# A hybrid decoder block with expert retrieval: the table that deals stages over the stream of expert steps is written anew

## The chip, the cores and the metric

The kernel runs on one core of a Trainium2 chip. The metric is the device time of one execution in microseconds. Work is spread over five instruction streams: TensorE (PE, with its weight loads PEld), VectorE (DVE), ScalarE (ACT), GpSimd (POOL, which here only issues gathers) and SyncE (SP, which only issues loads), and 16 DMA engines that all queues share.

## The reference

One decoder layer for 1024 tokens of width 1024, all in float32. Cut to what matters:

```python
h    = rmsnorm(x, ln1_w)
proj = h @ w_in                                   # 1024 x 3592: retention q,k,v,gate; delta-rule q,k,v,gate; a,b
y_r  = groupnorm(retention(rope(q), rope(k), v)) * silu(gate)          # 4 heads, in chunks of 128 tokens
y_g  = rmsnorm(gated_delta_rule(silu(conv(q,k,v)), decay, beta)) * silu(gate)   # 4 heads, chunks of 128
x    = x + concat(y_r, y_g) @ w_out
h2   = rmsnorm(x, ln2_w)
for each block of 128 tokens:                     # PEER
    q       = h2 @ peer_wq                        # 8 heads, two halves of 128
    s       = q . sub_keys                        # 128 scores for each half
    s1, s2  = top16 of each half;  best, pos = top16 of the 16 x 16 sums
    ids     = 128 experts for each token, gate = softmax(best)
    act     = gelu(u_tab[ids] . h2)               # 128 dot products for each token
    x      += sum over the 128 of (gate * act) * v_tab[ids]
y    = rmsnorm(x, lnf_w)
```

## The kernel before

The sequence is cut into 8 chunks of 128 tokens. For each chunk three kinds of work are done:

- **The stream of expert steps.** A chunk has 64 steps (`PAIRS`), 512 in all. In a step POOL issues two gathers (L466), each of 128 rows of 8 KB of the table that holds u and v side by side, into a ring of ten buffers `uv` (`RING`), so at most five steps are ahead. DVE multiplies the u half with `h2` and sums (L1229, two of them), ACT makes the gelu and two diagonal matrices (L894, L898, L904), and PE multiplies the v half by them into two PSUM banks (L500, four products written, eight matmuls in the trace). When PE has done a step, its two ring buffers are free and POOL may issue the gathers of the step five later.
- **The search** (`route`): the last query projections, the scores, and on DVE the top-16 search of a chunk in three groups of heads, each ending with its `ids` (L1595). POOL waits for the first group's `ids` before it issues the chunk's first gather. In the stretch of a search also lie, for three of the chunks, the **input projections** of what comes next: 28 products of 1024 x 256 weights for two chunks together (kinds "first" and "second": the weights are loaded once and used for both, `actT` and `actT_ahead`, L560 and L552).
- **The mixer** (`mix`): retention and delta rule of the next chunk, its output projection and its first two query projections.

All weights come in blocks of 1 MB through two buffers `wbuf`, issued by SP in a fixed order; a block's load waits until the block two before it has been used.

Each engine runs one list of instructions in order. What decides the order is how the stages are dealt over the stream: `window(n)` says between which two steps of the stream the search of chunk n lies, and the mixer of chunk n+1 fills the gap to the next window. Inside a stage each engine calls `upto(place)` at given fractions of it (`PIECES` are the shares of a mixer's 38 or so pieces), and `upto` puts in all the expert steps (turns) that lie before that place. So a longer window means more expert turns between the same pieces of search and projection:

```python
WINDOW = {"first": (16, 14), "second": (12, 8), None: (12, 8)}
    if n < 3:
        return ((-3, 22), (55, 83), (118, 138))[n]
    before, after = WINDOW[KIND[n + 1] if n + 1 < NCH else None]
    return PAIRS * n - before, PAIRS * n + after
```

PSUM has eight banks: two hold the running sums of the current chunk, the other six (`queue`) are taken in turn by everything else; each is given back together with the event that frees it, and `take` waits for that event.

## Time and profile before

| | |
|---|---|
| median of 3 runs | 3090.31 us (3090.22 to 3093.61) |
| the profiled execution: its own time | 3089.09 us |
| the profiled execution: span of its records | 3087.1 us |
| PE, DVE, ACT, POOL busy | 77%, 68%, 38%, 38% |
| moved by DMA | 1265.79 MB, 410 GB/s over the span |
| granted TensorE clock, mean | 0.882 of 2.4 GHz |

The busy shares say which engine has the most work over the whole span, not which one sets the pace of a stage. The rate of the DMA engines in short stretches is the more useful reading here, since no engine is busy throughout. In the rows below, `uv` is the ring of expert rows, `wbuf` the two weight buffers, `bank` a PSUM bank, `ids` the indices that the search hands to POOL. A step of the stream is eight L500 matmuls or two L1229 instructions.

### The profile page before, as it was taken

The page shows a single profiled execution, that of the slowest core. Times are in us where ns is not written, and L with a number is a line of the kernel's source. Part 1 is how long each engine was busy: PE and PEld are TensorE (multiplying, and loading weights), DVE is VectorE, ACT ScalarE, POOL GpSimd, SP SyncE. Part 2 cuts the span into 40 slices and gives each one's busy share as a digit, 9 for nine tenths or more (in the row PEclk, how much of TensorE's full clock was granted, in tenths as well). Part 3 has the DMA queues.
Part 4 walks back from the last instruction along what each step waited for, and adds up shares of the span by engine and source line. Part 5 has one row for each costly group of instructions (what it writes and reads, how often), then busy time and mean ns, then how long its engine had stood idle before and what let it go on. Part 6 is the DMA issues. An engine that isn't in the chain of part 4 may idle for free.

```text
span 3087.1 us, 36424 instructions
## 1 busy us (share of the span) xinstructions
PE 2369.2 (77%) x12400; PEld 1363.4 (44%) x12400; DVE 2086.2 (68%) x5601; ACT 1177.5 (38%) x3457; POOL 1168.8 (38%) x1030
## 2 busy tenths in 40 slices
PE   8876787997875787997886588799787567865655
PEld 7753355763551345663452144575345124531111
DVE  5476855758569854767748974666855986497454
ACT  2243443334434432445323533434443343233222
POOL 0032442234433542334433453333533454334443
PEclk9998898998997898998897788899889789987677
DMA  8399999999999999999999999999999999999998
GB/s 355 142 410 426 427 426 397 406 398 420 427 426 423 412 426 426 418 406 427 426 427 425 406 425 427 426 410 419 427 426 426 426 407 427 426 420 427 427 427 347
DMA packets 178890, 1265.79 MB, mean 410 GB/s; under 512 B 21648, under 2 KB 21904, under 8 KB 26256
## 3 DMA queue, kind: packets, MB, share of 16 engines
q0 software_dynamic: 147456, 1073.81, 83.2%
q1 hardware_dynamic: 28368, 183.72, 14.3%
q10 hardware_dynamic: 2880, 5.94, 0.5%
q8 instruction: 98, 1.61, 0.2%
q14 instruction: 88, 0.72, 0.1%
HBM read 1259.19 MB, written 4.19 MB: 409 GB/s over the span
## 4 chain that ended last, share of the span: by engine, by line
PE 38%; DMA 27%; DVE 23%; ACT 7%; issue 3%; POOL 1%; ACTq 0%; POOLq 0%; DVEq 0%
DMA uv<-uv_tab,ids 20%; PE bank L500 13%; DVE uv L1229 11%; PE bank L560 9%; PE bank L552 8%; DMA wbuf<-w 6%; PE bank L567 3%; DVE area L1286 2%; ACT diag L904 2%; DVE area L1531 1%; POOL uv L466 1%; DVE area L1527 1%; PE bank L527 1%; PE bank L582 1%; DVE arena L1587 1%
## 5 line engine op out<-in xcount | busy, mean ns | idle before, releaser
L466 POOL DMA_INDIRECT uv<-uv_tab,ids x1024 | 1168.2, 1141 | 1888.7 <-PE bank L500 1536.3
L1229 DVE CUSTOM_DVE_ANT_0 uv<-uv,h 128x1024 f32<-128x1024 f32 x1024 | 1236.9, 1224 | 726.0 <-DMA uv<-uv_tab,ids 719.7
L500 PE MATMUL bank<-uv,diag 128*64 128x512 f32 x4096 | 1184.5, 711 | 507.7 <-ACT diag L904 507.3
L500 PEld LDWEIGHTS bank<-uv,diag 128*64 128x64 f32 x4096 | 287.3, 155 | 1169.4 <-ACT diag L904 733.6
L898 ACT ACTIVATE gelu<-dots 128x2 f32<-128x2 f32 x512 | 104.2, 204 | 1328.5 <-DVE dots L1229 1327.7
L560 PE MATMUL bank<-actT,wbuf 128*128 128x128 f32 x2688 | 339.5, 288 | 36.3 <-DMA wbuf<-w 31.4
L560 PEld LDWEIGHTS bank<-actT,wbuf 128*128 128x128 f32 x2688 | 327.3, 203 | 85.8 <-issue 72.1
L904 ACT ACTIVATE diag<-gated,gelu 128x64 f32<-128x64 f32 x1024 | 300.7, 340 | 59.6 <-ACT gelu L898 1.6
L894 ACT ACTIVATE gated<-smalls,gate 128x64 f32<-128x64 f32 x1024 | 294.3, 336 | 12.4 <-DVE acc L1240 12.4
L552 PE MATMUL bank<-wbuf,actT 128*128 128x256 f32 x960 | 226.7, 390 | 20.5 <-DMA wbuf<-w 18.5
L552 PEld LDWEIGHTS bank<-wbuf,actT 128*128 128x128 f32 x960 | 181.4, 193 | 91.8 <-issue 47.8
L567 PEld LDWEIGHTS bank<-arena 128*128 128x128 f32 x1016 | 126.7, 199 | 62.0 <-issue 48.2
L567 PE MATMUL bank<-arena 128*128 128x128 f32 x1016 | 140.4, 291 | 3.8 <-DVE arena L1430 2.4
L898 ACT ACT_TABLE_LOAD x92 | 118.0, 1283 | 1.6
L1531 DVE FIND_INDEX8 area<-area,arena 128x8 uint32<-128x128 f32 (+1 forms) x384 | 100.5, 280 | 0.0
L617 PE MATMUL bank<-keys_sb,arena 128*128 128x128 f32 x256 | 47.3, 340 | 65.7 <-ACT arena L933 64.7
L552 PE MATMUL bank<-wbuf,actT_ahead 128*128 128x256 f32 x384 | 88.7, 384 | 0.0
L1527 DVE MAX8 area<-arena 128x8 f32<-128x128 f32 (+1 forms) x384 | 81.9, 275 | 6.3 <-ACT arena L1145 4.6
L1229 DVE DVE_READ_ACCUMULATOR2_ANT dots<- 128x1 f32 x1024 | 84.4, 82 | 0.0
L1286 DVE SCALAR_TENSOR_TENSOR area<-conv_in,conv_w,area 128x128 f32<-128x128 f32 x288 | 82.2, 348 | 2.5
L552 PEld LDWEIGHTS bank<-wbuf,actT_ahead 128*128 128x128 f32 x384 | 71.5, 190 | 23.6 <-issue 14.6
L617 PEld LDWEIGHTS bank<-keys_sb,arena 128*128 128x128 f32 x256 | 39.8, 237 | 90.3 <-ACT arena L933 77.5
(235 smaller groups left out, 1910.5 us busy)
## 6 DMA issues: line engine op xcount, KB each, us to landing
wbuf<-w SPq DMA_DIRECT2D x146, 1024.0 KB, 9.3
uv<-w SPq DMA_DIRECT2D x20, 1024.0 KB, 17.2
uv<-uv_tab,ids POOLq DMA_INDIRECT x1024, 14.7
acc<-x SPq DMA_DIRECT2D x8, 512.0 KB, 14.0
y<-acc ACTq DMA_DIRECT2D x14, 256.0 KB, 9.2
rowbuf<-x SPq DMA_DIRECT2D x5, 512.0 KB, 12.8
actT_ahead<-x SPq DMA_DIRECT2D x3, 512.0 KB, 18.7
keys_sb<-keysT ACTq DMA_DIRECT2D x1, 1024.0 KB, 14.2
```

The lines of the kernel that those rows point to most:

```text
L466: nc.gpsimd.indirect_dma_start(out=uv[i % RING][:, :, :].rearrange("p z d -> p (z d)"), out_offset=None, in_=uv_tab, in_offset=bass.Indire ...
L500: done = mm(sums[s // PAIRS][z][64 * j:64 * j + 64, :], diag[:, i % DIAGS, :], uv[i % RING][:, 1, 512 * z:512 * z + 512], start=False, sto ...
L552: last = mm(b[:, WB * half_:WB * half_ + WB], src[:, k, :], wb[:, k, :], start=(k == 0), stop=(k == KT - 1))
L560: last = mm(b[:, o:o + P], wb[:, k, P * i:P * i + P], src[:, k, :], start=(k == 0), stop=(k == KT - 1))
L567: last = mm(b[:, P * h:P * h + P], lhs[:, h, :], rhs[:, h, :], start=True, stop=True)
L894: made = A(gated[:, step % 2, j, :], stack, ACT.Copy, scale=gate[n % 2][:, j, pair:pair + 1])
L898: A(gelu[:, step % 2, :], dots[:, d0:d0 + 2], ACT.Gelu).then_inc(S["gelu"], 1)
L904: made = A(diag[:, (2 * step + j) % DIAGS, :], gated[:, step % 2, j, :], ACT.Copy, scale=gelu[:, step % 2, j:j + 1])
L1229: V.tensor_tensor_reduce(out=u, in0=u, in1=h2[n % 2][:, j, :], scale=1.0, scalar=0.0, op0=ALU.mult, op1=ALU.add, accum_out=dots[:, i % DOT ...
L1286: last = V.scalar_tensor_tensor(dst, src, conv_w[:, i, j:j + 1], dst, ALU.mult, ALU.add)
L1527: last = V.max(vals(t)[:, o:o + 8], src(t))
L1531: last = V.max_index(index(t)[:, o:o + 8], vals(t)[:, o:o + 8], src(t))
```

## The change

The rule of windows is replaced by a table of stages with the step at which each one ends. Worked out from both, the steps of the stream that each stage takes:

| stage | before | after |
|---|---|---|
| mixer 1 | 22 to 55 (33) | 22 to 52 (30) |
| search 1, with the inputs of chunks 2 and 3 | 55 to 83 (28) | 52 to 86 (34) |
| mixer 2 | 83 to 118 (35) | 86 to 117 (31) |
| search 2 | 118 to 138 (20) | 117 to 139 (22) |
| mixer 3 | 138 to 176 (38) | 139 to 172 (33) |
| search 3, with the inputs of chunks 4 and 5 | 176 to 206 (30) | 172 to 208 (36) |
| mixer 4 | 206 to 244 (38) | 208 to 242 (34) |
| search 4 | 244 to 264 (20) | 242 to 264 (22) |
| mixer 5 | 264 to 304 (40) | 264 to 300 (36) |
| search 5, with the inputs of chunks 6 and 7 | 304 to 334 (30) | 300 to 336 (36) |
| mixer 6 | 334 to 372 (38) | 336 to 371 (35) |
| search 6 | 372 to 392 (20) | 371 to 393 (22) |
| mixer 7 | 392 to 436 (44) | 393 to 432 (39) |
| search 7 | 436 to 456 (20) | 432 to 454 (22) |

`lead(n)` keeps the start of the input projections at a fixed number of steps after the start of their search (0.29 of 30 steps, not 0.29 of the longer stage), so that the projections get what a longer search adds. The two PSUM banks with the finished sums of a chunk go back into the rotation six steps after the chunk's end rather than at it (`SUMS_FREE`), and `take` passes over a bank that only a later instruction of the same chunk can free (`HELD`). The semaphore of the loads of `x` into `acc` becomes two. The diff also adds code for chunks whose output and query projections are made two at a time, but the list of such chunks, `JOINT`, is empty, so none of that code makes an instruction. No instruction of the computation is added or taken away, and the orders in which SP and POOL issue their transfers are the same rows as before.

```diff
+SUMS_FREE = 6
+HELD = {"NT": ("kT", "qk", "beta_row", "vT"), "attn": ("beta_row", "vT"), "ret_norm": ("Q3", "R3", "P4")}
+JOINT = ()
...
-WINDOW = {"first": (16, 14), "second": (12, 8), None: (12, 8)}
-def window(n):
...
+STAGES = [("route", -1, -1), ("mix", 0, -3), ("route", 0, 22), ("mix", 1, 52), ("route", 1, 86), ("mix", 2, 117),
+          ("route", 2, 139), ("mix", 3, 172), ("route", 3, 208), ("mix", 4, 242), ("route", 4, 264), ("mix", 5, 300),
+          ("route", 5, 336), ("mix", 6, 371), ("route", 6, 393), ("mix", 7, 432), ("route", 7, 454)]
...
+def lead(n):
+    if n < 2:
+        return 1
+    return (20 if n - 1 in JOINT else 30) / length(n - 1)
...
-                first = 0.25 if n < 2 else 0.29
+                first = 0.25 if n < 2 else 0.29 * lead(n)
...
+                if s % PAIRS == SUMS_FREE and s > PAIRS:
                     queue.extend((sums[-2][j], ("y_out", s // PAIRS - 1, j)) for j in range(2))
...
-                free, freed = queue.pop(0)
+                at_ = next(i for i, (_, e) in enumerate(queue) if e is None or e[1] != n or name not in HELD.get(e[0], ()))
+                free, freed = queue.pop(at_)
```

Three places show how the rows move.

On DVE, the last rows of the search for the first group of heads of chunk 1, up to the `ids` that POOL waits for. The number in `uv` is the ring buffer, so one L1229 (L1417 after the change) with its number is one half of a step. Before:

```order
L1229 ISA uv1,dots<-uv1,h2_0 128x1024
L1229 ISA uv2,dots<-uv2,h2_0 128x1024
L1589 TENSOR_REDUCE area<-arena 128x32
L1584 TENSOR_TENSOR arena<-area,iota_f 128x512
L1587 TENSOR_TENSOR arena<-arena,area 128x512
L1229 ISA uv3,dots<-uv3,h2_0 128x1024
L1501 RECIPROCAL st<-st 128x1 x2
L1229 ISA uv4,dots<-uv4,h2_0 128x1024
L1595 SCALAR_TENSOR_TENSOR ids1<-area 64x16 x4
```

And after the change:

```order
L1417 ISA uv8,dots<-uv8,h2_0 128x1024
L1715 RECIPROCAL st<-st 128x1 x2
L1805 TENSOR_REDUCE area<-arena 128x32
L1417 ISA uv9,dots<-uv9,h2_0 128x1024
L1800 TENSOR_TENSOR arena<-area,iota_f 128x512
L1803 TENSOR_TENSOR arena<-arena,area 128x512
L1417 ISA uv0,dots<-uv0,h2_0 128x1024
L1417 ISA uv1,dots<-uv1,h2_0 128x1024
L1811 SCALAR_TENSOR_TENSOR ids1<-area 64x16 x4
```

The `ids` stand behind half-step 121 (buffer `uv1`) and no longer behind half-step 124 (`uv4`): three gathers' worth of stream earlier.

On PE, in the input projections for chunks 4 and 5 (L552, after the change L633, is one product of one chunk; L500, after the change L580, is one step). Before:

```order
L552 MATMUL bank<-wbuf,actT 128x256 x8
L552 MATMUL bank<-wbuf,actT_ahead 128x256 x8
L500 MATMUL bank<-uv,diag 64x512 x4
L552 MATMUL bank<-wbuf,actT 128x256 x8
L500 MATMUL bank<-uv,diag 64x512 x4
L552 MATMUL bank<-wbuf,actT_ahead 128x256 x8
```

And after the change:

```order
L633 MATMUL bank<-wbuf,actT 128x256 x8
L633 MATMUL bank<-wbuf,actT_ahead 128x256 x8
L580 MATMUL bank<-uv,diag 64x512 x4
L633 MATMUL bank<-wbuf,actT 128x256 x8
L580 MATMUL bank<-uv,diag 64x512 x4
L633 MATMUL bank<-wbuf,actT_ahead 128x256 x8
L580 MATMUL bank<-uv,diag 64x512 x4
L633 MATMUL bank<-wbuf,actT 128x256 x8
L580 MATMUL bank<-uv,diag 64x512 x4
```

Before, two products without a step between them come about every third product; after, they are the exception. Counted over the whole projection, 18 steps lie among the 28 products for chunks 2 and 3 and 19 among those of each later pair; after, 23, 25 and 25.

On PE, in the mixer of chunk 3, from the state's update over the transposes of the mixed rows (L527, after the change L608) to the first block of the output projection. Before:

```order
L567 MATMUL bank<-area,rowbuf 128x128 x4
L500 MATMUL bank<-uv,diag 64x512 x4
L527 MATMUL bank<-tab,rowbuf 128x128 x8
L500 MATMUL bank<-uv,diag 64x512 x4
L552 MATMUL bank<-wbuf,actT 128x256 x8
```

And after the change:

```order
L648 MATMUL bank<-area,rowbuf 128x128 x4
L580 MATMUL bank<-uv,diag 64x512 x8
L608 MATMUL bank<-tab,rowbuf 128x128 x8
L633 MATMUL bank<-wbuf,actT 128x256 x8
L580 MATMUL bank<-uv,diag 64x512 x4
```

The product now follows the transposes, and what ACT has to copy between them, without a step of the stream in between.

## Rows read from the trace of the kernel before

**Rows 1.** The page: DMA rate in 40 slices, total, gather queue, weight blocks.

```profile
GB/s 355 142 410 426 427 426 397 406 398 420 427 426 423 412 426 426 418 406 427 426 427 425 406 425 427 426 410 419 427 426 426 426 407 427 426 420 427 427 427 347
DMA packets 178890, 1265.79 MB, mean 410 GB/s; under 512 B 21648, under 2 KB 21904, under 8 KB 26256
...
q0 software_dynamic: 147456, 1073.81, 83.2%
...
wbuf<-w SPq DMA_DIRECT2D x146, 1024.0 KB, 9.3
```

**Rows 2.** Stretches: length, busy PE, PEld, DVE, ACT, POOL; clock; DMA share; GB/s.

```profile
0.00:200.00 200.00, 166.25 (x1127) 140.09 (x1128) 110.96 (x387) 66.96 (x150) 23.28 (x29) 0.95 0.71 284
...
525.00:537.00 12.00, 3.30 (x10) 0.77 (x8) 8.38 (x35) 11.59 (x24) 3.43 (x4) 0.68 0.66 257
...
549.00:696.00 147.00, 142.36 (x805) 102.17 (x804) 92.64 (x281) 50.20 (x135) 42.92 (x40) 0.99 0.99 401
...
1000.00:1015.00 15.00, 9.47 (x30) 2.85 (x32) 14.72 (x44) 8.22 (x23) 5.93 (x6) 0.73 0.92 356
...
1272.00:1412.00 140.00, 135.36 (x746) 94.60 (x744) 90.33 (x264) 52.63 (x143) 44.34 (x40) 0.99 1.00 411
...
1725.00:1745.00 20.00, 7.30 (x26) 2.25 (x28) 19.62 (x57) 13.04 (x31) 8.01 (x8) 0.73 0.91 358
...
2020.00:2152.00 132.00, 127.36 (x690) 89.16 (x690) 86.23 (x257) 50.81 (x137) 43.17 (x38) 0.98 1.01 414
...
2465.00:2485.00 20.00, 7.76 (x26) 2.28 (x28) 19.62 (x56) 12.92 (x31) 7.56 (x8) 0.75 0.88 351
...
2760.00:2780.00 20.00, 13.05 (x36) 3.34 (x36) 19.79 (x81) 5.07 (x20) 8.59 (x7) 0.80 0.99 401
...
3050.00:3088.00 38.00, 17.47 (x54) 3.72 (x50) 15.20 (x27) 10.15 (x35) 4.04 (x4) 0.77 0.61 255
```

**Rows 3.** TensorE by line and shape, 549 to 690 us: count, busy us, mean ns.

```profile
L500 PE MATMUL bank<-uv,diag 128*64 128x512 f32 x154 | 37.9, 611 | 0.0
...
L552 PE MATMUL bank<-wbuf,actT 128*128 128x256 f32 x128 | 29.5, 383 | 0.0
L560 PE MATMUL bank<-actT,wbuf 128*128 128x128 f32 x192 | 23.2, 280 | 0.0
...
L493 PE MATMUL bank<-acc,tab 128*128 128x512 f32 x4 | 1.9, 594 | 0.0
```

**Rows 4.** Waits, 549 to 690 us: us in total, times, longest.

```profile
POOL uv L466 <- PE bank L500: 96.8, 20, 7.3
```

**Rows 5.** Timeline of GpSimd, 505 to 536 us: start, length.

```profile
511.03 0.93 POOL L466 DMA_INDIRECT uv<-uv_tab,ids  x1 [0.30 <-issue]
532.66 0.94 POOL L466 DMA_INDIRECT uv<-uv_tab,ids  x1 [20.69 <-DVE ids L1595]
```

**Rows 6.** Timeline of VectorE: half-step 121 of the stream.

```profile
520.58 1.23 DVE L1229 CUSTOM_DVE_ANT_0 uv<-uv,h 128x1024 f32<-128x1024 f32 x1
```

**Rows 7.** Stages whole, columns as in Rows 2: mixers 1, 2, 3 and search 4.

```profile
307.00:486.50 179.50, 145.45 (x816) 85.01 (x814) 121.92 (x279) 74.88 (x221) 76.58 (x66) 0.93 1.01 427
...
696.00:880.20 184.20, 150.67 (x832) 88.68 (x830) 122.10 (x268) 76.38 (x230) 81.09 (x70) 0.92 1.01 424
...
1002.70:1201.10 198.40, 160.37 (x858) 90.89 (x854) 132.79 (x299) 81.12 (x245) 87.37 (x76) 0.90 1.00 421
...
1614.50:1734.20 119.70, 69.35 (x311) 27.09 (x309) 107.45 (x361) 47.86 (x135) 46.08 (x40) 0.76 1.01 424
```

**Rows 8.** Timeline at the end of search 4, 1712 to 1748 us.

```profile
1731.58 6.71 PE L500 MATMUL bank<-uv,diag 128*64 128x512 f32 x24 [7.20 <-ACT diag L904]
...
1735.14 0.94 POOL L466 DMA_INDIRECT uv<-uv_tab,ids  x1 [8.23 <-PE bank L500]
```

**Rows 9.** Waits in mixer 1, 307 to 486.5 us.

```profile
DVE uv L1229 <- DMA uv<-uv_tab,ids: 36.1, 19, 3.7
```

**Rows 10.** L500 alone in mixer 3: length, PE busy, PEld busy, clock, DMA.

```profile
1002.70:1201.10 198.40, 83.48 (x308) 20.71 (x304) 0.90 1.00 421
```

More of the change, by code:

```diff
@@ L112, in uses_of @@
     return uses + rep
-KINDS = ("start", "alone", "first", "second")
+KINDS = tuple(dict.fromkeys(key(n) for n in range(NCH)))
 USES = {kind: uses_of(kind) for kind in KINDS}
@@ L867, in route @@
                     rest_of_queries(at)
+                elif key(n) == "first'":
+                    steps = iter(range(1, 9))
+                    for j in (2, 3):
+                        next_joint_queries(n + 1, j, lambda: at(next(steps) / length(n)))
+                    at(9 / length(n))
+                    banks = [take(n + 1, "s3" + mark) for mark in ("-", "")]
+                    for a in range(2):
+                        joint_scores(n + a, 3, banks[a])
+                    replicate(n + 1, "-")
+                elif n in JOINT:
+                    replicate(n, "", actT_ahead)
                 elif n > 0:
@@ L969, in inputs @@
                     act.wait_ge(first_in, 16 * N_FIRST)
[L970 removed]
+                first = 0.25 if n < 2 else 0.29 * lead(n)
                 at(first - 0.02)
```

281 lines of the change are left out of this document (221 added, 60 removed).

## The prediction

> **What bounds the kernel now.** I began with the page's line of DMA rates, because no engine is busy throughout. From the sixth of the 40 slices on it reads 426 or 427 GB/s again and again, with dips to 397 to 420, and never more [rows 1]. So 427 GB/s is what the transfers reach here, and the kernel is held by them wherever the rate stands there. All 1265.79 MB at 427 GB/s take 2964.4 us. The span is 3087.1 us, so 122.7 us are lost to stretches in which the transfers ran below that rate, and only these can be won back.
>
> Next I cut the span at the dips and asked for each stretch's rate [rows 2]. A stretch's loss is its length times (427 - rate)/427:
>
> - start, 0 to 200 us, 284 GB/s: 67.0 us. Its stages keep their places up to step 22.
> - end, 3050 to 3088, 255 GB/s: 15.3 us. Here nothing is left to load.
> - **A**, 525 to 537, 257 GB/s: 4.8 us.
> - **B**, the three joint input projections, at 401, 411 and 414 GB/s: 147 x 26/427 = 9.0, 140 x 16/427 = 5.2 and 132 x 13/427 = 4.0, together 18.2 us.
> - **C**, the ends of the searches of chunks 2, 4, 6 and 7: 2.5, 3.2, 3.6 and 1.2, together 10.5 us.
> - the rest, spread thin over all else: 122.7 less these, 6.9 us.
>
> Then I looked for who is late in A, B and C. In A it is the search: POOL issued a gather at 511.03 and the next at 532.66, after 20.69 us of waiting for `ids` [rows 5]. In B it is TensorE: it is busy 142.36 of 147 us, and POOL waits 96.8 us for the steps of L500 that free the ring [rows 2, 4]. In C it is VectorE: busy 14.72 of 15, 19.62 of 20 us [rows 2], and at the end of search 4 TensorE waits 7.20 us for ACT's diagonals, which hang on VectorE's dots, and POOL 8.23 us for TensorE [rows 8].
>
> A and C end on engines with work to spare elsewhere: the mixers hold the transfers at 421 to 427 GB/s with TensorE busy 81% to 82% [rows 7].
>
> **The change part by part.** The units: a step is two gathers. 1024 gathers move 1073.81 MB [rows 1], so a step is 2.097 MB or 4.91 us of transfer, a weight block of 1024 KB 2.46 us. TensorE's part of a step is eight of the 154 L500 records of 37.9 us, 1.97 us [rows 3]. VectorE's is twice 1.23 us, 2.5 us [rows 6]. All of this is moved, none added: the same gathers and blocks are issued in the same order on POOL and SP, so neither queue is passed by anything.
>
> *A, first `ids` of chunk 1.* They stand behind half-step 121 and not 124. In the trace half-step 121 ran at 520.58 us [rows 6]; the `ids` follow within 2 us, so POOL can issue at about 523 rather than 532.66. The transfers fell away only after 525 us [rows 2], as five steps were in the ring. I take the whole 4.8 us; the bounds are 0 and 4.8.
>
> *B, joint projections.* The 28 products are 12 of L560 and 16 of L552. Each line has a second group for the other chunk like the one shown, so the products and L493 take 2 x (29.5 + 23.2) + 1.9 = 107.3 us [rows 3]. Before, for chunks 2 and 3, with 18 steps among them: TensorE 107.3 + 18 x 1.97 = 142.8, transfers 18 x 4.91 + 14 x 2.46 = 122.8. TensorE is 20 us behind and 9.0 us were lost, so the ring and the stretches around cover some 11 us. For the later pairs (19 steps): 144.7 against 127.7, 17 behind, 5.2 and 4.0 lost. After: 23 steps, 152.6 against 147.4; 25 steps, 156.6 against 157.2. TensorE is then 5 us behind once and level twice, less than was covered before. I take 17.2 of the 18.2 us as won; the bounds are 0 and 18.2.
>
> *C, searches of 20 steps that become 22.* In search 4 VectorE worked 107.45 of 119.7 us [rows 7], and its transfers (20 steps and the four blocks of two query projections) need 98.2 + 9.8 = 108: its work alone fills the stage, and its waits make it late. Two steps more bring 9.8 us of transfer and 5 us of VectorE, a margin of 4.8 us. The mixer behind it opens with the convolutions, half a step tighter than before, which takes back (4.91 - 2.5)/2 = 1.2. The net 3.6 us stands against stalls of 1.2 to 3.6. I take 7 of 10.5, since it is so close; the bounds are 0 and 10.5.
>
> *The price: mixers of 30 to 39 steps for 33 to 44.* They give up 3, 4, 5, 4, 4, 3 and 5, 28 steps in all. Where the transfers hold the pace, a mixer shrinks by 4.91 us a step: mixer 1 from 179.5 to 165, mixer 2 from 184.2 to 165, mixer 3 from 198.4 to 174 [rows 7]. TensorE's own work falls by 1.97 to 2.2 a step, so it would be busy 139 of 165, 142 of 165, 150 of 174: 84% to 86%. No mixer shown has run so tight. What speaks for it is mixer 1: the tightest now, at 427 GB/s, and VectorE still waits 36.1 us there for rows that have not come [rows 9]; three steps fewer take 3 x (4.91 - 2.5) = 7 us of that. Mixers 3 to 7 keep at least the 33 steps that mixer 1 has now. The cost is bounded by 0 and by 28 x 4.91 = 137 us, nothing saved at all. I take 4 us, near mixer 1's zero, for 1 and 2, which go below what was shown. If that cover is gone, PE's late steps hold POOL, as in B.
>
> *The banks.* Four rather than six rotate for six steps after a chunk's end. Only the joint projections take banks then, two for each four products; the other pair has four products of 3.7 us [rows 3] to be emptied in. Cost 0; without that cover it is a wait of PE inside B, which its bound holds.
>
> Sum, against the profiled execution's own 3089.1 us: - 4.8 - 17.2 - 7 + 4 = - 25, so 3064. The median of the runs is 1.2 us above that execution: **3065 us**.
>
> **The rivals.** *The clock eats B.* Projections with a step between nearly all products are thinner work for TensorE. In B the granted clock is 0.98 to 0.99, nearly all at 2.4 GHz [rows 2]; in mixer 3 it is 0.90, a fifth of the time at 1.2 GHz, and a step there costs 83.48/38.5 = 2.17 us and not 1.97 [rows 7, 10]. A tenth dearer, B's TensorE time would be 168 and 172 against 147 and 157 of transfer, as far behind as now, and B gives nothing: 3089.1 - 4.8 - 7 + 4 + 1.2 = 3082. Against it: TensorE is needed for all of the stretch, so it has hardly an idle moment. The Trainium skill (TensorE: Matmul & The Clock Gate, Loop structure matters more than you think) warns that matmuls with waits between them run on the slow clock and advises to keep them back to back. By that rule the old order with its pairs of products would be the better one; this trace agrees so far that the clock is higher in B than in the mixers.
>
> *The mixers do not shrink.* A mixer is a chain through PE, DVE and ACT with a hop at almost every piece. If the chain cannot be done in less than mixer 1's 179.5 us, mixers 1, 2 and 3 are over their new transfer times by 14.5, 14.5 and 5.5: 35 us lost with POOL waiting for PE there. Stages that end late also hand VectorE's lateness to the searches, so C is not won: 3089.1 - 22 + 35 + 1.2 = 3103, slower. With a chain of 175 us it is even (10 + 10 + 1 against 22); from about 178 us it decides. For it: the pieces without a step between them, as in mixer 3's opening of the output projection. Against it: VectorE's 36.1 us of waiting for data in mixer 1 [rows 9], which is no chain.
>
> *It does not do what it says.* In B the DMA share stands at 0.99 to 1.01 [rows 2]: if those engines are busy and only slower there, spreading cannot help, and the gains of A and C (12) meet mixers that cost as much: 3090. Against it: POOL's 96.8 us on PE [rows 4].
>
> **How the numbers follow.** The forecast has 0.70, with 3054 (everything won, nothing paid, some of the 6.9 too) to 3076 of its own; the clock 0.10 at 3082; the mixers 0.12 at 3103; no effect 0.08 at 3090. The range of 3054 to 3085 holds the first two, 0.80, and leaves out the other two. A difference of 0.2%, 6 us, is about what a measurement of this kernel can tell from no change. Faster: 0.70 + 0.10 = 0.80; same: 0.08; slower: 0.12.
>
> **What the changed profile would show.** A: POOL's wait for `ids` near 520 us gone or under 10 us, no stretch under 380 GB/s there. B: above 420 GB/s with PE no longer at 97%, VectorE waiting for rows; a clock of 0.9 and the old rate would be the clock. C: stalls at the ends of searches 2, 4 and 6 under half. Mixers 1 and 2 near 165 us at 420 GB/s or more; mixers as long as before, with dips inside them, would make the prediction wrong.

## The result: 9 us faster where 25 were forecast

| | before | after |
|---|---|---|
| median | 3090.61 us (3090.16 to 3093.84, 7 runs) | 3081.80 us (3079.45 to 3084.45, 7 runs) |
| the profiled execution: its own time, its span | 3089.09, 3087.1 us | 3079.45, 3077.5 us |
| ratio | | 0.9968 (95% interval 0.9958 to 0.9978) |

On the chips of the experiments the kernel before takes 3093.4 to 3095.5 us. On one of them the changed kernel came to 3084.8 us against 3093.7, a ratio of 0.9969 (0.9958 to 0.9981): the same 9 us. The sign and the range of the forecast held, its size did not. That the time lies at the 3082 of the rival *the clock eats B* is luck: that rival wins C and nothing in B, and here most of B was won and nothing in C, as the losses by place show.

The page of the changed kernel has this line of DMA rates in 40 slices, to be held against [rows 1]:

```profile
GB/s 350 145 407 426 417 427 425 425 427 419 426 426 420 416 417 425 403 426 426 424 425 427 413 426 424 424 425 426 413 426 421 425 415 422 427 418 420 427 427 340
```

The deep dips are fewer, but there are more slices at 413 to 424. The stretches of [rows 2] and [rows 7], in the changed kernel (length, busy PE, PEld, DVE, ACT, POOL, clock, DMA share, GB/s; first the `ids` of chunk 1, then the three joint projections, mixers 1 to 3, and three ends of short searches):

```profile
520.00:535.00 15.00, 13.85 (x95) 9.42 (x95) 14.01 (x55) 8.31 (x35) 6.88 (x6) 1.00 1.01 427
540.00:700.00 160.00, 146.46 (x784) 97.11 (x780) 103.79 (x304) 58.24 (x161) 57.50 (x52) 0.98 1.01 426
1240.00:1400.00 160.00, 153.35 (x849) 104.01 (x848) 100.73 (x290) 56.74 (x158) 58.10 (x54) 0.99 1.00 415
1960.00:2130.00 170.00, 161.98 (x905) 108.00 (x902) 108.12 (x316) 62.94 (x189) 64.28 (x56) 0.99 1.01 425
303.00:466.00 163.00, 130.59 (x710) 75.28 (x710) 115.18 (x262) 72.67 (x210) 67.66 (x58) 0.92 1.01 422
701.00:860.00 159.00, 127.92 (x702) 75.08 (x702) 110.56 (x248) 68.93 (x206) 63.65 (x56) 0.92 1.00 423
989.00:1165.00 176.00, 139.46 (x734) 78.95 (x734) 122.66 (x275) 76.87 (x225) 68.60 (x63) 0.90 1.00 415
1000.00:1015.00 15.00, 12.09 (x60) 5.79 (x62) 14.83 (x47) 10.01 (x24) 5.65 (x7) 0.89 0.98 382
1720.00:1740.00 20.00, 15.17 (x70) 6.57 (x68) 19.62 (x59) 12.34 (x29) 8.74 (x9) 0.87 0.99 400
2465.00:2485.00 20.00, 15.13 (x58) 5.47 (x54) 19.62 (x57) 12.34 (x29) 7.69 (x9) 0.81 0.95 386
```

The place of the `ids` and the first joint projection now run at 427 and 426 GB/s; the second stays at 415, below the 420 that the prediction asked for. The stretches of the mixers run at 422, 423 and 415 GB/s where those of [rows 7] had 427, 424 and 421. The ends of the searches still dip, with VectorE busy throughout, as before: 1.6, 1.3 and 1.9 us are lost in the three shown, for 2.5, 3.2 and 3.6.

These mixer stretches are not cut at the same steps as [rows 7], which go by TensorE. From their first step to the first one behind them, mixers 1 to 3 took 180.8, 185.5 and 199.7 us on TensorE before and take 174.5, 181.5 and 185.5 now: 6, 4 and 14 us less, where 14.5, 19 and 24 were forecast. On VectorE they went from 179.5, 202.4 and 200.8 to 164.4, 170.0 and 176.7. So TensorE comes out of these mixers later than VectorE: it starts the first step behind them 18.5, 19.9 and 17.2 us after VectorE, where it was 9.6, 6.8 and 7.3. That is most of what the ring covers, five steps or 24.6 us at 4.91, but little is lost there yet: 0.3 us in steps 104 to 134, around the end of mixer 2.

GpSimd's timeline at the place of [rows 5] (start, length, idle time and what ended it) has no wait for `ids` left; its longest wait there is for TensorE:

```profile
517.43 0.94 POOL L545 DMA_INDIRECT uv<-uv_tab,ids  x1 [8.72 <-PE bank L580]
...
523.60 0.94 POOL L545 DMA_INDIRECT uv<-uv_tab,ids  x1 [3.99 <-PE bank L580]
```

VectorE waits more for rows in the first joint projection than it did when TensorE held the ring, though it waited before too. GpSimd's wait for TensorE hardly fell, from 96.8 to 91.2 us, so it does not tell the two cases apart (waits: total, times, longest; before, 549 to 690 us, then the changed kernel, 540 to 690 us):

```profile
DVE uv L1229 <- DMA uv<-uv_tab,ids: 37.4, 23, 3.3
```

```profile
POOL uv L545 <- PE bank L580: 91.2, 24, 7.0
...
DVE uv L1417 <- DMA uv<-uv_tab,ids: 53.6, 34, 3.0
```

**The losses by place.** I cut each trace into slices of 5 us, took (427 - rate)/427 x 5 as the loss of each slice from the transfers' own records, and sorted the slices by the step that VectorE had reached, so that kernels with other tables can be compared place by place. A second trace of the kernel before and two more of the changed schedule (one of them the run e4, in which only the banks differ) come from the experiments below. All numbers in us:

| place (steps) | before | again | after | again | e4 |
|---|---|---|---|---|---|
| search 1 with the first `ids` (50 to 88) | 15.3 | 15.6 | 0.6 | 0.7 | 0.6 |
| joint projections in search 3 (180 to 210) | 5.4 | 6.3 | 4.6 | 3.1 | 2.8 |
| joint projections in search 5 (310 to 338) | 4.2 | 5.7 | 0.8 | 6.7 | 1.4 |
| C: ends of searches 2, 4, 6, 7 and the openings behind them (about 134 to 150, 261 to 275, 388 to 402, 442 to 458) | 12.1 | 12.7 | 9.3 | 12.7 | 13.9 |
| openings of mixers 1 and 2 (27 to 50, 88 to 104) | 0.6 | 0.4 | 3.4 | 4.4 | 4.3 |
| all else in the mixers | 2.4 | 3.8 | 9.9 | 6.1 | 9.5 |
| rest, from step 10 on | 1.4 | 1.2 | 1.8 | 2.1 | 1.2 |
| sum | 41.4 | 45.7 | 30.3 | 35.7 | 33.8 |

The means go from 43.6 to 33.3: 10.3 won between the start and the tail (from step 505 on). Of this the start takes back 1.0 (67.0 and 67.9 before, 67.2, 69.4 and 68.7 after) and the tail 2.2 (14.4 and 14.9 before, 15.5, 17.6 and 17.3 after), so these traces lie 7 us apart on the mean, where the medians lie 9 apart. Start and tail scatter as such: over all twenty traces of this case, whose stages there hardly differ, they lose 67.0 to 72.3 and 13.9 to 17.6 us. Two things stand out. The 15 us of search 1 are gone in every trace. And of what was to be won in C nothing is, while the mixers lose 9 us more.

### The profile page after: what moved, and what is told of

It is laid out like the page before. It is cut to its first block, busy times and chain, and to the rows that moved or that the text cites. A ratio compares the mean times of both kernels' runs of the same rounds, so it can differ in the third digit from the quotient of the medians.

```text
span 3077.5 us, 36445 instructions
## 1 busy us (share of the span) xinstructions
PE 2353.2 (76%) x12400; PEld 1352.1 (44%) x12400; DVE 2084.6 (68%) x5601; ACT 1181.0 (38%) x3458; POOL 1162.0 (38%) x1030
## 2 busy tenths in 40 slices
DMA packets 178890, 1265.79 MB, mean 411 GB/s; under 512 B 21648, under 2 KB 21904, under 8 KB 26256
## 3 DMA queue, kind: packets, MB, share of 16 engines
q1 hardware_dynamic: 28368, 183.72, 14.4%
HBM read 1259.19 MB, written 4.19 MB: 411 GB/s over the span
## 4 chain that ended last, share of the span: by engine, by line
PE 35%; DMA 30%; DVE 22%; ACT 8%; issue 4%; POOL 1%; ACTq 0%; POOLq 0%; DVEq 0%
DMA uv<-uv_tab,ids 23%; PE bank L580 12%; DVE uv L1417 10%; PE bank L641 9%; DMA wbuf<-w 7%; PE bank L633 7%; PE bank L648 2%; DVE area L1500 2%; ACT diag L1033 2%; POOL uv L545 1%; ACT actT L1068 1%; DVE area L1745 1%; PE bank L663 1%; DVE area L1741 1%; PE bank L608 1%
## 5 line engine op out<-in xcount | busy, mean ns | idle before, releaser
L1417 DVE CUSTOM_DVE_ANT_0 uv<-uv,h 128x1024 f32<-128x1024 f32 x1024 | 1237.3, 1223 | 733.1 <-DMA uv<-uv_tab,ids 726.3
L580 PE MATMUL bank<-uv,diag 128*64 128x512 f32 x4096 | 1167.1, 701 | 519.1 <-ACT diag L1033 518.3
L580 PEld LDWEIGHTS bank<-uv,diag 128*64 128x64 f32 x4096 | 283.2, 153 | 1172.2 <-ACT diag L1033 743.7
L641 PE MATMUL bank<-actT,wbuf 128*128 128x128 f32 x2688 | 337.7, 287 | 39.4 <-DMA wbuf<-w 32.6
L641 PEld LDWEIGHTS bank<-actT,wbuf 128*128 128x128 f32 x2688 | 324.7, 201 | 86.6 <-issue 67.9
L633 PE MATMUL bank<-wbuf,actT 128*128 128x256 f32 x960 | 227.1, 390 | 27.5 <-DMA wbuf<-w 22.4
L633 PEld LDWEIGHTS bank<-wbuf,actT 128*128 128x128 f32 x960 | 180.5, 193 | 98.7 <-issue 49.7
L633 PE MATMUL bank<-wbuf,actT_ahead 128*128 128x256 f32 x384 | 89.8, 387 | 0.0
L633 PEld LDWEIGHTS bank<-wbuf,actT_ahead 128*128 128x128 f32 x384 | 71.8, 191 | 26.9 <-issue 17.8
L1417 DVE DVE_READ_ACCUMULATOR2_ANT dots<- 128x1 f32 x1024 | 83.5, 82 | 0.0
L641 PEld LDWEIGHTS bank<-actT_ahead,wbuf 128*128 128x128 f32 x576 | 65.7, 192 | 13.8 <-issue 13.8
## 6 DMA issues: line engine op xcount, KB each, us to landing
acc<-x SPq DMA_DIRECT2D x8, 512.0 KB, 13.8
```

The costliest lines, as they stand in the source:

```text
L580: done = mm(sums[s // PAIRS][z][64 * j:64 * j + 64, :], diag[:, i % DIAGS, :], uv[i % RING][:, 1, 512 * z:512 * z + 512], start=False, sto ...
L633: last = mm(b[:, WB * half_:WB * half_ + WB], src[:, k, :], wb[:, k, :], start=(k == 0), stop=(k == KT - 1))
L641: last = mm(b[:, o:o + P], wb[:, k, P * i:P * i + P], src[:, k, :], start=(k == 0), stop=(k == KT - 1))
L1417: V.tensor_tensor_reduce(out=u, in0=u, in1=h2[n % 2][:, j, :], scale=1.0, scalar=0.0, op0=ALU.mult, op1=ALU.add, accum_out=dots[:, i % DOT ...
```

## The experiments

Each ratio is to the kernel before, run beside it on the same chip, with its 95% interval; each trace is of one execution. The theories were these. Theory 1: A and B came as forecast, and the price is in the mixers, first thought to be in their openings, then in their length. Theory 2: the price is VectorE's work at a search's end and in the opening behind it. Theory 3: a longer short search gains, and the tighter opening behind it takes it back. Theory 4: the price is a hole in TensorE's steps, that is, a place in a mixer where the first product of the output projection follows the transposes without a step between. Each had a rival, told with its run.

**e1, more steps for the openings.** The first eight pieces of a mixer times 1.25.

```diff
-MIXED = ([2, 2.3, 1.7, 1, 1.6, 1.2, 2, 1.5]
+MIXED = ([2.5, 2.875, 2.125, 1.25, 2.0, 1.5, 2.5, 1.875]
```

> The changed kernel with the first eight pieces of every mixer (gates, convolutions, decays, delta-rule set-up) weighted 1.25 times, so that a mixer of 33 steps gives them 13.3 steps again, as 38 steps did, and its later pieces get fewer. Theory 1, that the shorter mixers lose time in their openings, where the chain over VectorE, ScalarE and TensorE is slower than the transfers: the dips near the openings of mixers 1, 2, 3, 5, 6 and 7 (about 12 us of lost transfer in all) shrink to under half, and the time falls by 5 to 8 us against the changed kernel, to 3074 to 3077. Rival, that a shortened mixer is short of time as a whole: the dips move to its later pieces, time within 3 us of 3082.

Measured: 3087.52 us, ratio 0.9982 (0.9973 to 0.9991). The openings were cured (C 3.9, openings of mixers 1 and 2 1.7), and the loss stood elsewhere: 13.1 in the rest of the mixers, 3.3 in search 1, 7.9 in search 5. The openings are where the stalls showed, not what set their sum. Search 5, with its 7.9 us, also scatters by itself, as is shown below.

**e2, e3: the joint searches alone, the short searches alone.** From the table before, e2 takes 52 to 86, 172 to 208 and 300 to 336 for searches 1, 3 and 5; e3 takes 22 steps for searches 2, 4, 6 and 7.

> The changed kernel with only searches 1, 3 and 5 (those with the joint input projections) at their new places, and searches 2, 4, 6 and 7 at the old ones; mixers of 30, 32, 34, 36, 36, 36 and 44 steps. By the prediction's terms the joint projections and the first ids are worth 22 us less what the mixers cost. Theory 1: the openings after searches 2, 4 and 6 get back 1 to 2 steps, so the time is that of the changed kernel or 1 to 4 us less, 3078 to 3082. Rival, that the longer short searches are worth 7 us as predicted: 3086 to 3089.

> The kernel with searches 2, 4, 6 and 7 at their new places (22 steps) and searches 1, 3 and 5 at the old ones; mixers of 33, 34, 37, 36, 40, 37 and 39 steps. As predicted: 7 us less than before, 3083 to 3084. Theory 1, that what the longer search gives, the tighter opening behind it takes: 0 to 3 us less than before, 3088 to 3091.

Measured: e2 3084.70 us, ratio 0.9974 (0.9965 to 0.9984), all of the change within the interval; e3 3094.11 us, ratio 1.0000 (0.9989 to 1.0010), nothing. So C paid nothing on balance, though in e3 it shrank to 6.0, by 6.4 us of the forecast 7, and in e2 it grew to 16.3. In e3's trace the 6.4 came back elsewhere: the later joint projections, whose searches it leaves alone, lost 14.7 us for 10.8, and the mixers 2 us more. The searches of chunks 2, 4 and 6 with the first steps of the mixer behind, in four kernels: before,

```profile
976.00:1053.00 77.00, 45.65 (x160) 15.38 (x162) 71.82 (x179) 41.92 (x102) 31.40 (x31) 0.78 0.99 411
1701.00:1780.00 79.00, 44.79 (x158) 14.22 (x158) 73.46 (x192) 44.65 (x107) 32.72 (x30) 0.75 0.98 407
2437.00:2521.00 84.00, 50.62 (x176) 15.79 (x174) 79.32 (x208) 48.63 (x120) 39.04 (x36) 0.78 0.98 408
```

e3, with 22 steps, and mixers 3 and 5 of 37 and 40 steps (38 and 40 before),

```profile
974.00:1049.00 75.00, 41.70 (x152) 14.13 (x154) 70.73 (x181) 41.85 (x102) 34.75 (x32) 0.82 1.01 418
1698.00:1776.00 78.00, 46.65 (x164) 14.85 (x160) 72.40 (x185) 44.65 (x107) 33.02 (x32) 0.78 1.01 422
2438.00:2524.00 86.00, 52.02 (x178) 16.32 (x174) 79.55 (x208) 48.74 (x120) 40.09 (x35) 0.78 1.00 416
```

e2, with 20 steps and mixers 3 and 5 of 34 and 36 steps,

```profile
969.00:1048.00 79.00, 50.24 (x174) 16.97 (x174) 73.82 (x182) 42.39 (x103) 34.64 (x31) 0.74 0.99 402
1693.00:1771.00 78.00, 44.23 (x154) 14.74 (x154) 73.50 (x192) 44.84 (x107) 33.02 (x31) 0.75 0.97 394
2430.00:2514.00 84.00, 48.73 (x176) 15.85 (x174) 79.31 (x208) 48.64 (x120) 39.70 (x36) 0.82 0.98 410
```

and the changed kernel, with both:

```profile
963.00:1044.00 81.00, 46.03 (x164) 14.64 (x162) 74.54 (x189) 41.91 (x102) 32.56 (x31) 0.79 1.00 412
1688.00:1765.00 77.00, 44.43 (x158) 14.23 (x154) 72.66 (x184) 44.24 (x107) 31.83 (x31) 0.80 1.00 413
2426.00:2512.00 86.00, 51.43 (x174) 15.60 (x174) 79.55 (x208) 48.75 (x120) 36.58 (x35) 0.76 1.00 416
```

VectorE is busy 92 to 94% of the time in all of them. The longer search lifts the rate by 7 to 15 GB/s, the shorter mixer lowers the first two by 9 and 13, and with both these two stand 1 and 6 above before in this trace, and 7 and 5 below it in the second one (404 and 402). One thing does not fit: in e13 and e15 below, with 22 steps and a mixer 3 of 37, the first of these stretches ran at 404 and 408 GB/s.

**e4, the banks.** They go back into the rotation at the chunk's end, as before.

```diff
-                if s % PAIRS == SUMS_FREE and s > PAIRS:
+                if s % PAIRS == 0 and s > 0:
```

> The changed kernel with the two banks of the finished sums put back into the rotation at the end of the chunk and not six steps later. Theory 1 and the prediction: no difference from the changed kernel, 3080 to 3084. Rival, that four banks hold up the joint projections behind steps 64, 192 and 320: 3 us less or better, 3079 and below.

Measured: 3085.62 us, ratio 0.9974 (0.9964 to 0.9984). No difference; e4 serves as another trace of the change.

**e5 to e8, the dose.** e5: 32, 33 and 33 steps for searches 1, 3 and 5, the short ones left alone. e6: search 1 only. e7: searches 3 and 5 only. e8: 40 steps for searches 3 and 5, 24 for searches 4, 6 and 7, and mixers 3 to 7 down to 31, 30, 34, 31 and 37.

> The changed kernel with only half of it: search 1 goes from 28 to 32 steps, searches 3 and 5 from 30 to 33, the short searches keep their 20 steps, and the mixers give up 2, 2, 2, 1, 2, 1 and 0 steps where the change takes 3, 4, 5, 4, 4, 3 and 5. Theory 1 (the mixers' price grows faster than the steps taken, because the first steps taken only use up what the ring still covers): the first input projections are then 4 to 5 us of TensorE behind more than covered at most, A is nearly all won, and the mixers cost some 3 us: about 3074 to 3079 against 3091 before, a ratio of 0.994 to 0.996, better than the change. Rival (the price is in proportion to the steps): half the gain of the change, ratio 0.998 to 0.999.

> The kernel before, of which only search 1 is changed: mixer 1 ends at step 52, search 1 at 86 (34 steps, the projections get the six more), and mixer 2 has 32 steps; every later stage as before. It has the whole of A (4.8) and half of B (9.0, the first projections). Theory 1 (A and B come as forecast, the price is in the mixers that were shortened): 13 us won, less what mixers 1 and 2 lose in the change's trace (1.7 and 1.5): a ratio of 0.9962 to 0.9970, at least the change's whole gain with a fifth of the steps moved. Rival (what is won at the first projections is lost later whatever the mixers are, since the stream runs into the next late stage anyway): ratio 0.998 to 1.0.

> The kernel before, of which only searches 3 and 5 are changed: 36 steps for 30, taken from mixers 3 to 6 (34, 34, 36, 36 steps for 38, 38, 40, 38). It has B at the two later pairs (5.2 and 4.0 us to be won) and no part of A. Theory 1: those mixers lose about what the two pairs give, a ratio of 0.999 to 1.001. Rival (the mixers of 34 to 36 steps cost as little as mixer 1 does with 33, as the prediction had it): 8 us won, a ratio of 0.9970 to 0.9978.

> The changed kernel with mixers 3 to 7 each shorter by another 2 to 4 steps (31, 30, 34, 31 and 37 for 33, 34, 36, 35 and 39), the steps going to searches 3 and 5 (40 for 36) and to the short ones (24 for 22). The joint projections were level with the transfers at 36 already, so nothing is left to be won there. Theory 1 (a mixer's chain makes TensorE's steps late, and the price grows with each step taken): 10 to 25 us slower than the changed kernel, a ratio against the kernel before of 1.000 to 1.006. Rival (the price is not in the mixers' length): as the changed kernel, 0.996 to 0.9975, or less if the short searches gain by another two steps.

Measured: e5 3086.46 us, 0.9976 (0.9965 to 0.9986). e6 3087.94, 0.9981 (0.9973 to 0.9990): search 1 fell from 15 to 0.7, but the median kept 5 of these 14 us. In its trace search 5, which is the old one, lost 10.7 us (4.2 and 5.7 before): steps 314 to 320, with the beginning of the projections, ran at 363 GB/s and a clock of 0.88, for 424 and 1.00 in the kernel before. The openings of mixers 1 and 2, both shortened here by three steps, lost 3.9. e7 3093.02, 0.9999 (0.9990 to 1.0009; its mixer 4 has 36 steps, not the 34 of its expectation): the two later pairs fell to 3.0 and 0.6, and C rose to 18.2. e8 3081.14, 0.9962 (0.9949 to 0.9975): no slower with the shortest mixers of all. The ratios of e6 and e7 together make 0.9980, inside e2's interval. e7 came as Theory 1 had it, e5 in neither of its two ranges, and e6 just inside that of its rival, by which what is won is lost at the next late stage. Theory 1, a price that grows with the steps taken, fell with e8.

**e9, less work in the openings.** Two of the four taps of the convolutions left out from chunk 1 on, so the delta rule works on other values.

```diff
-                    for j in range(4):
+                    for j in (range(4) if n == 0 else (0, 3)):
```

> The changed kernel with half of the convolutions left out from chunk 1 on (two of the four taps, 24 instructions of 0.29 us, 7 us of VectorE's work in the opening of each mixer); nothing else changes. Theory 2 (what the change pays is VectorE's work at the end of a search and in the mixer's opening behind it: some 11 us of the changed kernel's losses lie there): these losses fall under 4 us, and the kernel is 6 to 9 us faster than the changed one, a ratio of 0.9945 to 0.9955 against the kernel before. Theory 1 (the hops of the mixer's chain through TensorE set the price): the dips stay, at most 2 us faster than the changed kernel, 0.9965 to 0.9978.

Measured: 3082.85 us, 0.9960 (0.9946 to 0.9974). The openings answered at once. The opening of mixer 1, and a stretch of mixer 2's, in the kernel before, in the changed kernel, and then in e9:

```profile
320.00:355.00 35.00, 24.45 (x93) 8.91 (x93) 29.94 (x76) 19.18 (x49) 16.48 (x14) 0.76 1.01 426
725.00:745.00 20.00, 10.83 (x40) 2.64 (x36) 18.03 (x34) 5.86 (x23) 11.14 (x10) 0.82 1.01 428
```

```profile
320.00:355.00 35.00, 24.77 (x100) 9.82 (x99) 30.72 (x75) 18.57 (x45) 16.75 (x15) 0.80 0.99 406
725.00:745.00 20.00, 14.07 (x65) 5.42 (x62) 19.76 (x38) 5.55 (x21) 12.15 (x11) 0.91 0.96 396
```

```profile
320.00:355.00 35.00, 25.71 (x100) 9.30 (x97) 30.54 (x72) 18.46 (x48) 17.61 (x14) 0.80 1.01 427
725.00:745.00 20.00, 12.93 (x64) 5.66 (x62) 18.90 (x35) 5.53 (x21) 12.41 (x11) 0.91 1.01 419
```

VectorE had become denser there with the change (29.94 to 30.72 of 35 us, 18.03 to 19.76 of 20). So it is VectorE's work that makes the dips in these openings (together 3.4 to 0.7), and C fell to 7.0. But the rest of the mixers lost 15.7, and with 49 us of VectorE's work left out (24 instructions of 0.29 us in seven mixers) the kernel was some 2 us faster than the changed one, inside both intervals. Theory 2 is right on the place and wrong on the sum.

**e10, e11, e12.** e10: 33 steps for searches 3 and 5, the rest given back to mixers 3 to 7. e11: the transposes of the normed rows ahead of the input projections made three times. e12: the first tap of two parts of the convolutions on ScalarE:

```diff
+                    for i in range(4 * part, 4 * part + 4):
+                        last = A(conv[:, i, :], conv_in[c.set][:, i, 0:P], ACT.Copy, scale=conv_w[:, i, 0:1])
+                    last.then_inc(S["tap"], 1)
...
```

> The changed kernel with searches 3 and 5 of 33 steps instead of 36 and the steps given back to mixers 3 to 7 (35, 35, 38, 36 and 40 for 33, 34, 36, 35 and 39); search 1 keeps 34 and the short searches 22. Theory 2: openings and searches' ends lose some 3 us less, the two later projections some 2 more: as the changed kernel within the interval, 0.9960 to 0.9975. Rival (three steps are enough for the later pairs, since only 5.2 and 4.0 us were lost there, and every step given back to a mixer counts): 3 to 6 us faster than the changed kernel, 0.9950 to 0.9965.

> The changed kernel with the transposes of the normed rows ahead of each input projection made three times (32 matmuls more for a pair of chunks, the same values written again). It asks whether the loss left at the start of the projections is TensorE's clock: in the traces so far the first six steps there (180 to 186, 308 to 314) show granted clocks of 0.76 to 1.0, and those with 0.77, 0.78 and 0.84 lost 4.6, 7.9 and 5.1 us where those above 0.9 lost 0.8 to 3. If more work ahead of the projections raises the clock earlier: a clock above 0.9 in both stretches, 2 to 4 us faster than the changed kernel, 0.9955 to 0.997. If the added work only delays the steps there: a loss of 3 to 6 us more in these stretches, 0.9975 to 0.999.

> The changed kernel with the first tap of two of the three parts of each convolution made by ScalarE instead of VectorE (8 of the 48 instructions of a mixer's opening, 2.3 us of VectorE's time, some 2.7 of ScalarE's); the whole computation is done. Theory 2: each opening and search's end with a dip of 1 to 3 us loses up to 2 us less; 3 to 6 us faster than the changed kernel, 0.9950 to 0.9965. Theory 1: no difference, or slower, since ScalarE stands between the dots and the diagonals that TensorE waits for: 0.9970 to 0.9985.

Measured: e10 3086.43 us, 0.9970 (0.9959 to 0.9980); e12 3084.84, 0.9966 (0.9952 to 0.9979), with the openings of mixers 1 and 2 down to 1.5 and no gain in the time. e11 3088.00, 0.9979 (0.9970 to 0.9988): the granted clock of the first six steps of the later projections was 0.97 and 0.95, the projections lost 2.3 and 3.7 us all the same, and search 1 lost 4.0 for 0.6. The ratio is in the range of the expectation's other branch, that the added matmuls only delay the steps behind them; the losses at the two later places, no larger than the change's, do not show that.

**e13 to e16, and both kernels again.** e13 takes the steps for searches 3 and 5 from mixers 4 and 6, which do not open behind a short search. e14 is e13 with e12's taps. Then the weights of the pieces, with e13's table (e15) and with the change's (e16), so that a step lies between the transposes of the mixed rows and the output projection in all later mixers:

```diff
-         + [1.2, 0.8, 0.7, 0.8, 1.3, 0.8, 1.2, 0.8, 0.7, 0.8, 0.5, 0.8] + [0.6, 0.8, 1.4, 0.6])
-PIECES = {key(n): MIXED + [1.15] * 4 + [0.8, 0.8] + [1.15] * 4 for n in range(NCH)}
+         + [1.2, 0.8, 0.7, 0.8, 1.3, 0.8, 1.2, 0.8, 0.7, 0.8, 0.5, 0.8] + [0.6, 0.8, 1.4, 1.2])
+PIECES = {key(n): MIXED + [1.05] * 4 + [0.75, 0.75] + [1.1] * 4 for n in range(NCH)}
```

> The changed kernel with other numbers in the table: mixers 3 and 5, which open behind a short search, get 37 and 39 steps (33 and 36), mixers 4 and 6, which open behind a joint one, 32 and 33 (34 and 35), the later joint searches 34 and 35 (36); the short searches keep 22. Theory 3 (a longer short search gives some 6 us over its three places and the end, and a tighter opening behind it takes as much): the ends of the searches lose 6 us and not 9 to 14, the openings of mixers 4 and 6 stay cheap, and the kernel is 4 to 6 us faster than the changed one. Rival (any mixer made shorter pays, wherever it stands): mixers 4 and 6 lose what 3 and 5 save, as the changed kernel within 2 us.

> The placed table together with ScalarE's first taps. Theory 3: both act in different openings (the taps showed less loss in those of mixers 1 and 2, the table is to show it in those of 3 and 5): 5 to 8 us faster than the changed kernel. Rival: as that kernel, since a stall that is taken out of an opening comes back in the middle of the mixer.

> The changed kernel once more, on the chip of the experiments, for a second trace. If the losses by place are the program's own, the first joint projections lose under 1 us again, the ends of the searches 9 to 14 and the mixers 10 to 14, and the ratio is 0.9965 to 0.9975. If they are scatter, single places differ by more than 3 us from the first trace.

> The kernel before once more, for a second trace on this chip: the stretch of search 1 loses 13 to 16 us again, the two later joint projections 3 to 8 each, the ends of the searches 11 to 13, and the mixers under 5.

> The placed table with other weights of pieces: the piece between the transposes of the mixed rows and the output projection gets 1.2 for 0.6, the output products 1.05 for 1.15, the transposes of the normed rows 0.75 for 0.8 and the query products 1.1 for 1.15. In mixers 2 to 7 a step then stands between the transposes and the first product. Theory 4 (the hole in TensorE's steps is the price): the dips of 5.8 us in mixer 4, of 5.3 in mixer 6 and of about 1 in mixer 7 go to under 1 us each, and the kernel is 6 to 10 us faster than the placed one: a ratio of 0.9935 to 0.9955. Rival (the mixers of 32 and 33 steps are too short as such, the lateness only shows at that place): the dips move within the mixers, 0.9960 to 0.9975.

> The changed kernel with the same weights as the run before and its own table of stages. In mixers 3, 5 and 7 a step then stands between the transposes and the first product, where the change had none. Theory 4: the losses at steps 150 to 172, 275 to 300 and 404 to 430, 2 to 4 us together in the changed kernel's traces, go to under 1; the searches' ends and the mixers' first openings stay; 2 to 4 us faster than the changed kernel, 0.9955 to 0.9965. Rival: no difference, 0.9968 to 0.9975.

Measured: e13 3085.84 us, 0.9970 (0.9959 to 0.9981); e14 3085.50, 0.9973 (0.9963 to 0.9982); e15 3083.73, 0.9967 (0.9955 to 0.9979); e16 3086.90, 0.9971 (0.9962 to 0.9980). None differs from the change. In e13 C fell to 6.0 as Theory 3 has it, and mixers 4 and 6 lost 5.8 and 5.3 us (steps 210 to 244 and 352 to 372) as its rival has it; in e14, with the same table, C was 11.7. What mixer 4 lost in e13 can be read on TensorE (start, length, operation, idle time and what ended it):

```profile
1524.42 1.94 PE L578 MATMUL bank<-uv,diag 128*64 128x512 f32 x8
1528.50 1.09 PE L606 MATMUL bank<-tab,rowbuf 128*128 128x128 f32 x8 [2.14 <-DVE st L1676]
1533.79 6.01 PE L631 MATMUL bank<-wbuf,actT 128*128 128x256 f32 x16 [4.19 <-ACT actT L1066]
1539.73 1.94 PE L578 MATMUL bank<-uv,diag 128*64 128x512 f32 x8
```

(In the kernels with one line in place of the table, line numbers are two lower.) Between the step at 1524 us and the one at 1540 there are two waits and a product that took 6.01 us for the 3.72 of the next ones, at a granted clock of 0.61. TensorE's steps are 15.3 us apart, and GpSimd waited 13.1 us for TensorE (waits of 1520 to 1556 us):

```profile
POOL uv L543 <- PE bank L578: 21.9, 5, 13.1
```

In e15 a step stands in the gap, on the slow clock, and the rate around it rises. e15's timeline, then the stretches around the gap in mixers 4 and 6, in e13 and in e15:

```profile
1525.82 1.09 PE L606 MATMUL bank<-tab,rowbuf 128*128 128x128 f32 x8 [2.14 <-DVE st L1676]
1529.04 3.68 PE L578 MATMUL bank<-uv,diag 128*64 128x512 f32 x8 [2.13 <-ACT diag L1031]
1532.65 4.22 PE L631 MATMUL bank<-wbuf,actT 128*128 128x256 f32 x16
```

```profile
1500.00:1562.00 62.00, 50.18 (x260) 30.28 (x258) 35.55 (x68) 20.91 (x75) 26.27 (x21) 0.94 0.96 396
2239.00:2308.00 69.00, 55.15 (x259) 32.66 (x257) 36.29 (x71) 20.86 (x74) 24.24 (x21) 0.88 0.98 395
```

```profile
1496.00:1559.00 63.00, 52.40 (x264) 31.23 (x264) 35.53 (x67) 22.01 (x79) 25.44 (x21) 0.92 1.00 414
2236.00:2302.00 66.00, 53.29 (x267) 31.48 (x265) 36.90 (x71) 22.25 (x80) 26.67 (x23) 0.92 1.01 423
```

With the hole closed, mixers 4 and 6 lost 3.6 and 0.8 us, and all else in the mixers came to 10.4 for 16.6 in e13. So the hole can cost, but it need not: e2 has it in mixers 2, 4, 5 and 6 and lost 4.5 us at the first, of 32 steps, and under 1 at each of the others, of 36; the kernel before has it in mixer 1, of 33 steps, at no loss. And e15's ratio is in the range of its rival, that mixers of 32 and 33 steps are too short as such. In the change the hole stands in mixers 3, 5 and 7; e16 closed it there, and the steps named in its expectation lost 0.4 us together, for 3.4, 2.1 and 1.3 in the three traces of the change. All else in the mixers lost 9.9 us, no less than there, and the ratio again is the rival's. Of e8, which happens to have no hole in any mixer, the same sum is 7.4. The second traces kept to their expectation, with one place that did not: search 5 lost 6.7 us where the first trace of the same program had lost 0.8.

That place goes with the clock. The first six steps of the projections in search 5, in the first trace of the change and in the second:

```profile
1960.51:1992.58 32.07, 29.60 (x210) 21.26 (x207) 23.48 (x81) 15.72 (x53) 14.02 (x12) 1.00 1.01 425
```

```profile
1965.93:1997.95 32.02, 29.81 (x168) 19.80 (x165) 23.48 (x80) 13.84 (x47) 12.17 (x10) 0.77 0.96 379
```

TensorE's timeline there, first trace and second:

```profile
1965.68 1.95 PE L754 MATMUL bank<-w_ab_sb,actT 128*128 128x8 f32 x16
1969.59 1.94 PE L580 MATMUL bank<-uv,diag 128*64 128x512 f32 x8 [1.96 <-ACT diag L1033]
1971.46 1.95 PE L754 MATMUL bank<-w_ab_sb,actT_ahead 128*128 128x8 f32 x16
```

```profile
1971.09 1.95 PE L754 MATMUL bank<-w_ab_sb,actT 128*128 128x8 f32 x16
1975.00 3.68 PE L580 MATMUL bank<-uv,diag 128*64 128x512 f32 x8 [1.96 <-ACT diag L1033]
1978.62 3.59 PE L754 MATMUL bank<-w_ab_sb,actT_ahead 128*128 128x8 f32 x16
```

The same rows, the same wait of 1.96 us, and behind it once 2.4 GHz (1.94 us for a step) and once 1.2 (3.68). From there on TensorE's next two steps, the L754 between them and the first group of L641 took 9.7 us in the first trace (1.94, 1.95, 1.94, 3.84) and 15.5 in the second (3.68, 3.59, 3.68, 4.51). It came out 5.8 us later, and the place lost 5.9 us more. In these six steps alone the second trace loses 32 x (427 - 379)/427 = 3.6 us, the first 0.2; another 2.8 are lost in the 41 us behind them, at the full clock already:

```profile
1997.95:2039.22 41.27, 41.27 (x296) 30.45 (x296) 27.57 (x89) 14.19 (x44) 16.84 (x14) 1.00 0.98 398
```

Of the eleven traces with 36 or 40 steps in search 5, those with a clock of 0.77, 0.78 and 0.84 there lost 6.7, 7.9 and 5.1 us; the eight at 0.90 to 1.00 lost 0.6 to 4.7, with a mean of 2.2. The clock is not all of it: with 33 to 35 steps, clocks of 0.76, 0.77, 0.83 and 0.88 there went with 5.4, 3.1, 2.0 and 1.5 us (e10, e15, e14, e13). The Trainium skill (TensorE: Matmul & The Clock Gate, Part 1: The HAM clock gate) states that the number of matmuls on the slow clock varies between runs of one kernel; the two traces agree.

## Why the prediction was right in sign and wrong in size

Its terms against the means of the losses by place. Their sum is that of these traces; the medians have -9:

| term | forecast | measured |
|---|---|---|
| A and the first joint projection (4.8 + 9.0) | -13.8 | -14.8 |
| the two later joint projections (17.2 less 9.0) | -8.2 | -4.3 |
| C | -7 | -0.4 |
| the mixers' price | +4 | +8.9 |
| start, tail and rest | 0 | +3.6 |
| sum | -25 | -7.0 |

- **What bounds the kernel** was right: the transfers still run at 426 or 427 GB/s wherever nothing is late. That the losses add up to the difference of the spans is no further sign of it, since both kernels move the same 1265.79 MB.
- **A** was right: the wait for `ids` is gone, 427 GB/s.
- **B** was right for the first projection, and the mechanism for all three: the rate is up, VectorE waits longer for rows, the clock over the projections is 0.98 to 0.99. The rival that *the clock eats B* fell as it was put. But for the later pairs, which won 4.3 of 8.2, the step "TensorE is then 5 us behind once and level twice, less than was covered before" failed. It took the whole projection at 2.4 GHz, and the largest losses now go with a beginning at 1.2. In search 3 the first six steps had clocks of 0.77, 0.92 and 0.92 in the three traces, and the place lost 4.6, 3.1 and 2.8 us; in e16, with 1.00, it lost 0.4.
- **C** is the step that failed most. A longer short search can give what was forecast at its place: 6.0 and 6.0 were lost in e3 and e13 for 12.1 and 12.7, though neither kernel's time gained by it. What was under-sized is the mixer's opening "half a step tighter than before, which takes back (4.91 - 2.5)/2 = 1.2". The opening is the first eight pieces of a mixer, 13.3 of its 37.9 units of weight, 35%; with four to five steps fewer in mixers 3, 5 and 7 that is 1.4 to 1.8 steps, at 4.91 - 2.5 = 2.41 us each 3.4 to 4.2 by estimate, against 4.8 given. e2 and e7, with shorter mixers 3 and 5 behind searches of 20 steps, show the term by itself: C went up to 16.3 and 18.2. The pattern has a scatter of 2 to 3 us, and two runs do not fit it: e5 (17.8 with mixers half as much shorter) and e14 (11.7).
- **The mixers' price** was 9 and not 4. The rival *the mixers do not shrink* fell in what it forecast, 35 us lost and no gain, but not in all it says: on TensorE mixers 1 to 3 shrank by 6, 4 and 14 us only, and TensorE left them later than before, within the ring's five steps. The failed step is to judge a mixer by its sums, "84% to 86%" of TensorE and VectorE's 36.1 us of waiting for rows over the whole of mixer 1 [rows 9]. That cover shrank by twice what was said: from VectorE's first step of mixer 1 to its last it waited 32.9 us for rows before and 17.5 after, 15 us less and not 7. And the sums are means over a stage whose opening is VectorE's: 3.5 of the 8.9 us are lost in the openings of mixers 1 and 2, the other 5.4 in single places of the later mixers that change from trace to trace. The rows that the prediction named for that rival, the product that follows the transposes in mixer 3, were a small part of it: 1.9 us in one trace, 0.1 and 0.2 in the two others.
- **The banks** cost nothing, as said.
- *It does not do what it says* fell too: spreading helped wherever a projection was spread.

What stays open is why the sum moves so little, and so what sets the mixers' 5.4 us. Openings with more steps (e1), with less work (e9, e12), mixers that are longer (e10), better placed (e13) or without the hole (e15, e16) each but e10 lost less at the place that was treated, and the sums stayed at 32.6 to 34.9, for 30.3 to 35.7 of the change. Each edit moves steps on all engines, so other places became tight; that is seen in the traces, but no run separates it from a stall that is merely handed on through the ring. A larger ring would tell them apart; it was not tried. No kernel here is shown to be faster than the changed one; e8 has the lowest median.

## What to carry to other kernels

Judge a stage by its densest stretch and not by its mean: a mixer in which TensorE is busy 82% can open on a VectorE that is busy 19.8 of 20 us, and steps taken from the stage are taken there too. Where a fixed number of steps is dealt out anew, price the giver at the same places and with the same care as the taker, and in pairs, since a longer search and a shorter opening behind it are one stretch. When each repair works at its place and the time stands still, compare the losses place by place in several traces of one program before the next repair, since a single place scatters here by 6 us.
